# One tap of a causal convolution from VectorE to ScalarE, and one wait fewer before phase 2

## The edit

Tap 3 (the position's own tap) and the bias are now computed by ScalarE out of the PSUM bank, as two activations with the function Identity, per-partition scale and bias, behind its copy to `xs`. VectorE keeps taps 0, 1 and 2. The bank of `xa` is now released by the second of the new activations, and the counts of `v_cv` go by 6 for a step where they went by 8. Apart from this, ScalarE no longer waits for the last stores of `m_scr` ahead of phase 2. (`col` gives one column of constants; `CW` and `CB` are the places of taps and bias.)

```diff
--- before.py
+++ after.py
@@ -191,7 +191,7 @@
 
         p_idf, v_rk, v_zero, v_cst, a_sp, v_ch, v_id = [sem(n) for n in "p_idf v_rk v_zero v_cst a_sp v_ch v_id".split()]
         a_ss, p_rs, p_dg, a_rb, v_h = sem("a_ss"), sem("p_rs"), sem("p_dg"), sem("a_rb"), sem("v_h")
-        p_xs, a_xs, p_ha, v_cv, a_xcb = sem("p_xs"), sem("a_xs"), sem("p_ha"), sem("v_cv"), sem("a_xcb")
+        p_xs, a_xs, a_c3, p_ha, v_cv, a_xcb = [sem(n) for n in "p_xs a_xs a_c3 p_ha v_cv a_xcb".split()]
         a_thr, a_thi, a_a, a_e2, p_cl, a_sq = [sem(n) for n in "a_thr a_thi a_a a_e2 p_cl a_sq".split()]
         v_xi, v_u, v_sc, p_ca, a_tg, v_tg, v_ya = [sem(n) for n in "v_xi v_u v_sc p_ca a_tg v_tg v_ya".split()]
         p_xb, a_xb, p_hb, p_pl, v_mean, v_df = [sem(n) for n in "p_xb a_xb p_hb p_pl v_mean v_df".split()]
@@ -207,7 +207,7 @@
 
         emptied1 = {}
         for q in range(NQ):
-            emptied1["xa", q] = a_xs, q + 1
+            emptied1["xa", q] = a_c3, 2 * q + 2
             emptied1["ga", q] = v_tg, q + 1
             emptied1["r", q] = a_thr, 2 * q + 2
             emptied1["i", q] = a_thi, 2 * q + 2
@@ -418,7 +418,7 @@
 
                 def halo_in(q):
                     if q >= 2:
-                        e.wait_ge(v_cv, 8 * (q - 1))
+                        e.wait_ge(v_cv, 6 * (q - 1))
                     if q >= 8:
                         e.wait_ge(p_ha, q - 7)
                     e.tensor_copy(out=xs[q % 2][:, :, 0:3],
@@ -714,10 +714,16 @@
                         spread(j + 1)
                     if q < NQ:
                         if q >= 2:
-                            e.wait_ge(v_cv, 8 * (q - 1))
+                            e.wait_ge(v_cv, 6 * (q - 1))
                             e.wait_ge(p_ha, q - 1)
                         bank = filled1(e, "xa", q)
                         e.activation(out=xs[q % 2][:, :, 3:T + 3], in_=bank[:], func=AF.Copy).then_inc(a_xs, 1)
+                        if q >= 4:
+                            e.wait_ge(v_sc, 2 * (q - 4) + 2)
+
+                        for c in range(2):
+                            e.activation(out=bx[q % 4][:, c, :], in_=bank[:, c, :], func=AF.Identity,
+                                         scale=col(CW + 24 + 2 * s + c), bias=col(CB + 2 * s + c)).then_inc(a_c3, 1)
                     if q % 2 == 1 and q >= 3 and q <= NQ + 1:
                         for i in (q - 3, q - 2):
                             e.wait_ge(p_cl, i + 1)
@@ -766,7 +772,7 @@
                             e.wait_ge(v_yb, 2 * (q // 2))
                         e.activation(out=sgb[:], in_=bank[:], func=AF.Tanh, scale=0.5).then_inc(a_sg, 1)
                     if q < NQ:
-                        e.wait_ge(v_cv, 8 * q + 8)
+                        e.wait_ge(v_cv, 6 * q + 6)
                         if q >= 2:
                             filled1(e, "i", q - 2)
                         e.activation(out=flat(xcb[q % 2]), in_=bx4[:, q % 4].rearrange("p c t -> p (c t)"),
@@ -778,8 +784,6 @@
 
                 e.wait_ge(v_m, NQ)
                 e.wait_ge(p_ca, NQ)
-                for b in range(2):
-                    e.wait_ge(d_m[b], 16 * NQ // 2)
                 for t in range(NU + 2):
                     if t >= 2:
                         i = t - 2
@@ -880,16 +884,12 @@
                         s, x, y = q % 4, xs[q % 2], bx[q % 4]
                         e.wait_ge(p_xs, q + 1)
                         e.wait_ge(a_xs, q + 1)
-                        if q == 0:
-                            e.wait_ge(v_cst, 2)
-                        if q >= 4:
-                            e.wait_ge(v_sc, 2 * (q - 4) + 2)
-                        for c in range(2):
-                            e.tensor_scalar(out=y[:, c, :], in0=x[:, c, 0:T], scalar1=col(CW + 2 * s + c),
-                                            scalar2=col(CB + 2 * s + c), op0=ALU.mult, op1=ALU.add).then_inc(v_cv, 1)
-                        for tap in range(1, 4):
+                        for tap in range(3):
                             for c in range(2):
-                                e.wait_ge(v_cv, 8 * q + 2 * tap + c - 1)
+                                if tap == 0:
+                                    e.wait_ge(a_c3, 2 * q + c + 1)
+                                else:
+                                    e.wait_ge(v_cv, 6 * q + 2 * tap + c - 1)
                                 e.scalar_tensor_tensor(out=y[:, c, :], in0=x[:, c, tap:tap + T],
                                                        scalar=col(CW + tap * 8 + 2 * s + c), in1=y[:, c, :], op0=ALU.mult,
                                                        op1=ALU.add).then_inc(v_cv, 1)
```

## The program it belongs to

```python
def causal_depthwise_conv(x, w, b):            # CONV_WIDTH = 4
    xp = jnp.pad(x, ((0, 0), (CONV_WIDTH - 1, 0), (0, 0)))
    y = b
    for k in range(CONV_WIDTH):
        y = y + xp[:, k:k + s, :] * w[k]
    return y

    h = rmsnorm(x, norm_g[i]);  z = h @ w_in[i]
    xa, ga, xb, gb, ma, mb = jnp.split(z, split_points, axis=-1)
    xa = causal_depthwise_conv(xa, conv_w[i], conv_b[i])
    ya = rg_lru(xa, ...) * jax.nn.silu(ga)     # gates r, i from xa; h_t = a_t h_(t-1) + u_t
    yb = multiscale_pool(xb, ...) * jax.nn.silu(gb)
    merged = sigmoid(ma) * (ya @ w_proj_lru[i]) + sigmoid(mb) * (yb @ w_proj_pool[i])
    x = x + merged @ w_out[i]                  # phase 2 from here on
    x = x + sigmoid(rmsnorm(x, ...) @ w_ple_gate[i]) * (p[i] @ w_ple_proj[i])
    return rmsnorm(x, final_g)
```

## The kernel as it stood

| | before |
|---|---|
| time, median of 3 runs | 1170.05 us (1169.68 to 1171.07) |
| the profiled execution: time / span of its slowest core | 1171.34 us / 1169.8 us |
| spans of the 8 cores | 1159.1 to 1169.8 us |
| granted TensorE clock of the slowest core | 0.976 |
| busy over the span: TensorE, VectorE, ScalarE, GpSimd | 91%, 83%, 61%, 34% |
| TensorE's waits for VectorE's `sgb` (L877), 200 to 860 us | 11.6 us in 12 waits |
| TensorE's waits for VectorE's `thg` (L919), 200 to 860 us | 3.4 us in 11 waits |
| loads of `mI` at 880 to 905 us, issue to landing | 4.0 to 5.7 us |

### Its profile

One profiled execution on the slowest core, in us unless ns is written; L12 is line 12 of the kernel. 1 busy time (PEld: TensorE's weight loads), 2 busy tenths in 40 slices (PEclk: granted clock), 3 DMA queues, 4 the chain that ended last, 5 costly groups with the idle time before them and its releaser, 6 DMA issues.

```text
span 1169.8 us, 27132 instructions; the slowest of 8 cores (1159.1 to 1169.8 us)
## 1 busy us (share of the span) xinstructions
PE 1059.7 (91%) x8448; PEld 822.5 (70%) x8448; DVE 966.2 (83%) x1675; ACT 708.5 (61%) x1268; POOL 397.9 (34%) x680
## 2 busy tenths in 40 slices
PE   1676889979999999999999999999997999999994
PEld 1455777868888888888888888888884444444442
DVE  1799966869999999999999999999843777877775
ACT  1677745546667777667776677766612555555553
POOL 4755512222334333334333343332201333333432
PEclk9888999989999999999999999999998999999998
DMA  9999182260221202112021211100065455455541
GB/s 192 186 192 185 45 131 51 38 127 20 80 62 42 73 19 79 61 43 75 20 77 35 68 61 36 55 20 15 15 196 181 132 173 164 159 170 171 170 153 75
DMA packets 54558, 112.55 MB, mean 96 GB/s; under 512 B 5120, under 2 KB 26752, under 8 KB 54016
## 3 DMA queue, kind: packets, MB, share of 16 engines
q1 hardware_dynamic: 41424, 89.67, 23.4%
q0 software_dynamic: 12848, 21.11, 12.9%
q10 hardware_dynamic: 144, 0.04, 0.0%
HBM read 106.73 MB, written 29.88 MB: 117 GB/s over the span
## 4 chain that ended last, share of the span: by engine, by line
PE 52%; DVE 20%; issue 14%; DMA 8%; ACT 3%; POOL 2%; DVEq 1%; ACTq 0%; POOLq 0%; SPq 0%
PE ps L542 37%; PE qs L652 5%; PE qs L638 5%; DMA w_f_sb<-w_in 3%; DVE hT L821 3%; DMA m_scr<-mT 2%; DVE bx L893 2%; DMA xin<-x 2%; DVE be L914 2%; DVE th L975 1%; DVE bx L888 1%; PE qs L659 1%; DVE bx L957 1%; DVE xr L966 1%; ACT junk L809 1%
## 5 line engine op out<-in xcount | busy, mean ns | idle before, releaser
L542 PE MATMUL ps<-hT,w_f_sb 128*128 128x256 bf16 x3072 | 377.9, 278 | 31.4 <-DVE hT L821 22.0
L542 PEld LDWEIGHTS ps<-hT,w_f_sb 128*128 128x128 bf16 x3072 | 306.1, 100 | 74.5 <-issue 33.8
L542 PE MATMUL ps<-hT,w_m_sb 128*128 128x256 bf16 x2048 | 235.8, 273 | 11.6 <-DVE sgb L877 11.6
L542 PEld LDWEIGHTS ps<-hT,w_m_sb 128*128 128x128 bf16 x2048 | 199.5, 98 | 37.6 <-issue 14.6
L893 DVE SCALAR_TENSOR_TENSOR bx<-xs,cst,bx 128x256 f32<-128x256 f32 x384 | 188.2, 555 | 0.3
L495 POOL TENSOR_SCALAR be<-be 128x512 f32<-128x512 f32 x64 | 76.2, 1190 | 189.5 <-ACT be L749 188.9
L542 PE MATMUL ps<-ya,w_pl_sb 128*128 128x256 bf16 x1024 | 123.3, 274 | 2.1 <-DVE thg L919 2.1
L652 PE MATMUL qs<-w_pg_sb,x1nT 128*128 128x512 bf16 x512 | 120.9, 379 | 2.6 <-ACT x1nT L797 2.6
L638 PE MATMUL qs<-w_out_sb,mI 128*128 128x512 bf16 x512 | 117.2, 383 | 1.8 <-DVE thb L856 1.3
L404 POOL TENSOR_SCALAR stat<-stat 128x1 f32<-128x1 f32 (+1 forms) x80 | 42.1, 527 | 214.4 <-ACT x1n L802 148.6
L542 PEld LDWEIGHTS ps<-ya,w_pl_sb 128*128 128x128 bf16 x1024 | 100.5, 98 | 14.4 <-issue 2.4
(11 more groups left out here) (94 smaller groups left out, 1700.5 us busy)
## 6 DMA issues: line engine op xcount, KB each, us to landing
xT<-xT SPq DMA_DIRECT2D x64, 256.0 KB, 5.1
xr<-x SPq DMA_DIRECT2D x32, 512.0 KB, 4.1
y<-xr SPq DMA_DIRECT2D x32, 512.0 KB, 2.6
xin<-x SPq DMA_DIRECT2D x31, 512.0 KB, 3.9
m_scr<-mT SPq DMA_DIRECT2D x64, 128.0 KB, 1.7
mI<-m_scr SPq DMA_DIRECT2D x16, 512.0 KB, 5.1
w_f_sb<-w_in POOLq DMA_DIRECT2D x12, 512.0 KB, 30.7
w_m_sb<-w_in POOLq DMA_DIRECT2D x8, 512.0 KB, 48.5
```

Source lines behind the costliest of these rows:

```text
L542: ins = e.matmul(bank[:, c, :], lhsT=w[:, blk + c, k, :], rhs=src[:, k, :], start=(k == 0), stop=(k == nk - 1))
```

## Measured

The edit hardly moved the run time (-0.27%).

The change made the kernel faster by 0.27%: 1169.21 us against 1171.29 us (medians of 20 runs each), with a ratio of 0.9973 and a 95% interval of 0.9963 to 0.9983. That is about 3 us where 18 had been forecast. The medians are over all runs; the ratio leaves out those in which one die ran disturbed.

A forecast was written before the change was run, and what follows sets the result against it. TensorE was taken as nearly full, its idle time hanging on VectorE and capping the middle's gain. Middle 14, early stage 4 and phase 2 0.5 sum to about 18 us off 1170: 1152 us predicted, range 1144 to 1163.

The forecast's parts named there:

- The step that failed: Middle, 200 to 850 us: VectorE's relief exceeds TensorE's wait, so only TensorE's idle time caps the gain, 13 to 16 us.
- VectorE's relief: Middle: two operations of 786 ns leave VectorE in each step, giving it 1.6 us a step, some 6 us a tile.
- 9.6 of 12.4 us a step: Middle: ScalarE's busy time per step goes from 8.7 to about 9.6 us of about 12.4, so it has room.
- The rival named in the prediction: Activations ahead of the gates delay `r`, `i`, `xcb`; a quarter of 61 us reaching TensorE gives about 1185 us; slower: 0.04.
- The early stage: Early on, about eight steps of 10 us bound by VectorE gain half a microsecond each, 4 us.
- The start of phase 2: Square sum could start four microseconds earlier, but the next `mI` lands at about 895 to 896 us: gain 0 to 1 us.

## Review

### Why the prediction was wrong

The direction was right, and the size was off by a factor of about six: 18 us were forecast and about 3 came.

**The main cause.** TensorE's idle time in the middle hardly fell, because it hangs on one operation of VectorE. This is the one on `sgb`, the gate of the pooling branch, which empties a PSUM bank; it stood in VectorE's order behind the whole step before it and behind the merges. The change made the way to this operation shorter in one step of a tile and longer in another. TensorE's named waits between 300 and 850 us were 12.9 us before and 12.4 us after, in 10 waits for `sgb` before and 20 after. With this operation moved ahead of the merges, to the head of its step, and nothing else changed, they fell to 1.4 us, and the kernel after took 0.9764 of the time before. Between two kernels that both had the operation there, the change brought a ratio of 0.989, about 13 us. So most of the 18 us exists, but only with another order of VectorE's work; in the order as it was the change could not bring it.

**The step that failed** is the one that said: VectorE gets 1.6 us a step, some 6 us a tile, more than the 1.2 us that TensorE waits in a tile, so the gain is capped by TensorE's idle time alone. Three things are wrong in it, and the second and third decide. The steps of a tile are numbered 0 to 3 here.

- VectorE's relief was mis-sized. The two operations that were taken from VectorE had cost 786 ns each, but part of that was time in which GpSimd's window sums of the pooling branch held them up. The taps that stayed took this over: 538 to 669 ns in the mean. Net, VectorE won 64.1 - 34.0 = 30.1 us in the 43 steps from 300 to 850 us, 0.70 us a step for the 1.6 forecast. With the window sums cut to two columns the taps fell to 482 ns, and the wait behind the step in which they had run beside VectorE vanished. Even so this term alone would not have changed the forecast: four times 0.70 us a tile is still more than 1.2. By the Trainium skill, "GPSIMD Engine Reference", section "Specifications", the two engines contend when VectorE's instruction has two SBUF inputs or runs in a 2-port mode; that fits the taps, which read `xs` and `bx`, and these runs agree.
- A sum over a tile was set against a wait that is made within one step. From `xs` of step 3 (ScalarE's copy that begins the convolution) to the end of `sgb` behind it, the way got 0.85 us shorter (574.35 to 591.21 us before, 574.20 to 590.21 us after), and TensorE's waits there, for `sgb` and for `thg`, fell from 1.22 to 0.53 us. What was won in the other steps of the tile did not help there.
- ScalarE was judged by its busy share, 9.6 of 12.4 us a step, and this figure came true (154.69 us in 200). But in every second step it has one unbroken chain from `xs` to `thg`, the gate of the recurrent branch, with two table loads of 1.28 us and the roots in it, and the two activations lengthened this chain in step 1 from 7.66 to 8.59 us. VectorE waited for it, 23.0 us in all from 300 to 850 us for 0.6, and so TensorE got a new wait of about 0.5 us behind step 1. With the square roots and their table loads left out, this wait vanished and the middle gained 46 matmuls, 5.0 us; the same omission in the kernel before gained nothing (ratio 1.0015), so the limit came with the change. The rival named in the prediction, that the activations delay the chain of the gates, was thus real; the prediction priced it at a quarter of 61 us, and it cost about 0.5 us a tile.

**The early stage.** Four us were forecast, half a microsecond in each of about eight steps, because VectorE was busy 24.24 of 25 us there. No such gain shows. Counted in matmuls done, of which all kernels have the same number, the kernel after was by 150 us 14 ahead (721 for 707, mean of 8 cores), about 2 us at the pace of that stage (some 325 in 50 us), and by 300 us 3 ahead, where the cores of one execution differ by about 100. From 100 to 300 us the named waits of TensorE came to 30.1, 26.1 and 32.3 us on the cores 0, 3 and 6 before, and to 31.7, 26.1 and 29.1 us after. The change brought a new one there: TensorE waits for the bank of `xa`, which the second of the new activations now releases, 5.8 us on core 0, 1.1 us on core 6, not at all on core 3. With `sgb` first in both kernels, the change was 50 matmuls ahead at 300 us, 5.5 us, with cores from 1895 to 2017 and from 1932 to 2065. This points the same way as in the middle, but one execution of each does not show it, and which wait took the four us stays open.

**The start of phase 2** was right. Against the first product of phase 2 the square sum came 4.2 us earlier, and the second product waited 4.72 us for `mI`, the merged blocks read back, instead. Taken alone, the removal of ScalarE's wait gave 1.0004 (0.9994 to 1.0013).

Open: the count of matmuls explains about 1.8 us of the gain by 820 us, and the mean span of the 8 cores in the two profiled executions fell by 1.3 us (1164.8 to 1163.5), while the ratio stands for 2 to 4 us. The profiled execution of the kernel after took 1170.38 us, more than its median, so it may show less than the typical gain. The rest was not traced.

### What to carry to other kernels

Work taken off a nearly full engine helps the engine that waits for it only where it shortens the way to the very operation that is waited for. So measure that way in both engines' orders, step by step, before counting the saving; a sum per tile and a busy share hide it. Where a wait hangs on an operation that frees a buffer, first try to move that operation forward: here this gave 15 us without any change of load, and made the change of load worth 13 us, where alone it was worth 3.

An operation that is slow because another engine runs beside it does not take its whole duration with it when it is moved. Price the saving by its duration where it runs undisturbed, here two in 0.73 us for the 1.57 us of the mean; 0.70 us a step is what VectorE won.

### What the runs showed of the hardware

The hold-up between VectorE and GpSimd follows the number of GpSimd's operations and not a certain instruction of VectorE: beside four window sums six taps took 5.50 us, beside the two of step 1 3.71 us, and in steps without them 2.46 to 2.81 us. Beside four sums, one tap goes with each sum: in the kernel after the four sums took 1.09, 1.08, 1.07 and 0.73 us, the four taps that ran beside them 1.40, 1.30, 1.29 and 0.95 us, and the last two, with no sum beside them, about 0.47 us each. In the kernel before, the two operations that the change took away ran beside the first two sums, 1.28 and 1.30 us. Once they were gone the next two taps stood there instead, and the step was left with its four hold-ups: from 6.17 us for eight operations (575.49 to 581.66 us) to 5.50 for six, 0.67 us less.

Leaving out the square roots in the kernel before made it slightly slower, 1.0015 (1.0003 to 1.0028), with VectorE's three-operand taps at 572 ns for 538. This was not expected. It may be that the work of the engines fell together otherwise; no run here shows why.
